# Loading each expert matrix of a mixture-of-experts layer as two transfers of 512 KB

## The chip, the cores and the metric

The kernel runs on one core of a Trainium2 chip. The metric is the device time of one execution, in microseconds (us). Three executions of the kernel before took 1120.4, 1119.38 and 1122.89 us; their median, 1120.4 us, is what the changed kernel is compared with. A profile of one further execution shows when each engine and each DMA queue was busy. The engines are TensorE (PE, with its weight loads as PEld), VectorE (DVE), ScalarE (ACT), GpSimd (POOL) and SyncE (SP); sixteen DMA engines move data between HBM and the core's SBUF.

## The reference, cut to what matters

The layer is a decoder layer: two attention mixers, then a shared expert and 64 routed experts on 512 tokens of 1024 features, each token going to 8 experts. All is float32. The change touches the routed experts alone:

```python
def moe_ffn(h, w_router, router_bias, w_gate_e, w_up_e, w_down_e, w_gate_s, w_up_s, w_down_s):
    scores = jax.nn.sigmoid(h @ w_router)
    _, top_idx = lax.top_k(scores + router_bias, TOP_K)
    ...                                   # gates: normalised scores of the chosen experts, times 2.5
    def block(args):
        xb, gb = args
        hg = jnp.einsum('td,edf->tef', xb, w_gate_e)      # (64, 1024, 256)
        hu = jnp.einsum('td,edf->tef', xb, w_up_e)        # (64, 1024, 256)
        hmid = jax.nn.silu(hg) * hu * gb[..., None]
        return jnp.einsum('tef,efd->td', hmid, w_down_e)  # (64, 256, 1024)
    ...
    return routed + swiglu(h, w_gate_s, w_up_s, w_down_s)
```

The three matrices of an expert are 1 MB each, so 64 experts are 192 MB, and each is read once.

## The kernel before

The attention part and the dense products take the first 440 us or so. Then come four tiles of the shared expert and the 64 routed experts, one after another. An expert takes only the tokens that chose it, in a tile of up to 96 slots.

**The work of one expert.** POOL gathers the expert's token rows from HBM into SBUF by an indirect DMA (L596) and, two experts later, adds its result rows into the output in HBM by another indirect DMA, the scatter (L602). Both are on DMA queue 0, in one order, with a small `turn` operation (L592) ahead of each. PE transposes the gathered rows (L1849), multiplies them by the gate and up matrices (L1821, 24 products of 128x512) and, after the nonlinearity, by the down matrix (L1835, 12 products). For precision each operand is split into a high and a low part: ACT makes the high part of gate and up in four chunks (L953) and of down in two halves (L903), DVE the low parts (L1433, L1444). ACT also copies the transposed rows (L962), applies silu (L913), and copies the result out of PSUM into the y buffer that the scatter reads (L921).

**What orders it.** All engines run the experts in one fixed order and meet through semaphores. A scatter waits until the one before has landed (`scattered`, 16 for each). There are two y buffers, so ACT's copy of a result waits until the scatter two before has landed; in ACT's order the copies of the next expert's weights stand around it. There are four weight slots (`wgu`, `wd`, in the tensors `arena` and `arena_x`).

**The loads.** SP issues all weight loads on DMA queue 1, in `load_w` (L495 to L500). Its loop (L537 on) does for expert k: wait until DVE has made the low parts of gate and up of expert k - 4, whose slot is taken; load gate and up; wait until the down matrix of expert k - 4 is split; load down. Source and destination of a load are 128 partitions with 8 KB each, contiguous on both sides: eight rows of 256 numbers for gate and up, two of 1024 for down. ACT waits on the load's own semaphore (`w_in_sem`) before it splits a matrix, with the count that `lands` gives.

Of the kernel before, what the change touches and what calls it, by code (L numbers as in the profile page):

```python
# [50 lines left out]
def layer(nc, x, g_mix, w_in, q_norm_a, k_norm_a, q_norm_b, k_norm_b, rel_bias, b_forget, w_gate, b_gate,  # L51
# [4 lines left out]
    E, D, F = w_gate_e.shape  # L56
    N = x.shape[1]
    x_rows, out_rows = x[0], out[0]
    NT, ND, NF = N // P, D // P, F // P
# [5 lines left out]
    HALF = ND // 2  # L65
    RING = ND + HALF
    ROUNDS = -(-N // SLOTS)
    SH = NT
# [81 lines left out]
    with ctx:  # L150
# [3 lines left out]
        def sem(name):  # L154
            return ctx.enter_context(nc.semaphore(name))
# [161 lines left out]
        w_in_sem = [[sem(f"w_slot{n}_{k}") for k in "gud"] for n in range(4)]  # L317
# [27 lines left out]
        def after(eng, s, n):  # L345

            if not isinstance(n, int) or n > 0:
                eng.wait_ge(s, n)

        def lands(k, per, slot):  # L350

            if isinstance(k, int):
                return per * (k // 4 + 1)
            return (k - slot) * (per // 4) + per
# [39 lines left out]
        def _(sp):  # L394
# [72 lines left out]
            for w in range(2):  # L467
                for h in range(2):
                    src = bass.AP(share_dram, (2 * w + h) * NG * N, [[0, HEAD_DIM], [N, NG], [1, N]])
# [25 lines left out]
            def load_w(n, k, e):  # L495

                t = (w_gate_e, w_up_e, w_down_e)[k]
                src = t[bass.ds(e, 1)].rearrange("o (p j) f -> p (o j) f", p=P)
                dst = (wgu[n][:, 0], wgu[n][:, 1], wd[n])[k]
                sp.dma_start(dst, src).then_inc(w_in_sem[n][k], 16)  # L500


            sp.wait_ge(merged_ready, ND)
# [33 lines left out]
            with sp.Fori(1, E // 4) as m:  # L537
                for n in range(4):
                    k = 4 * m + n
# [109 lines left out]
        def _(act):  # L649
# [250 lines left out]
            def split_wd(slot, h, high=wd_hi):  # L900

                cols = slice(h * 512, (h + 1) * 512)
                return nc.scalar.activation(high[:, :, cols], wd[slot][:, :, cols], ACT.Copy)  # L903
# [8 lines left out]
            def silu_of(n):  # L912
                return nc.scalar.activation(silu[n], psG[n][:, 0:F], ACT.Silu)  # L913

            def copy_midT(n, rows):

                these = held if rows == SLOTS else (lambda t: t)
                return nc.scalar.activation(these(midT[n][0]), these(psM[:, 0:NF * P].rearrange("p (j s) -> p j s", j=NF)), ACT.Copy)

            def copy_y(n, h):  # L920
                return nc.scalar.activation(y[n][:, h * 512:(h + 1) * 512], psY[h][:], ACT.Copy)  # L921

            def silu_i(it, n):
                act.wait_ge(gu_psum, it + 1)
                after(act, mid_ready, it - 1)
                silu_of(n).then_inc(silu_ready, 1)

            def y_i(it, n):
                after(act, scattered, 16 * (it - SH - 1))
                for h in range(2):  # L930
                    act.wait_ge(y_psum, 2 * it + h + 1)
                    copy_y(n, h).then_inc(y_ready, 1)

            def midT_i(it, n, rows):
                act.wait_ge(midT_psum, it + 1)
                after(act, y_psum, 2 * (it - 1))
                copy_midT(n, rows).then_inc(midT_hi, 1)

            def wd_i(it, slot):
                act.wait_ge(w_in_sem[slot][2], lands(it - SH, 16, slot))  # L940
                for h in range(2):
                    act.wait_ge(y_psum, 2 * it - 1 + h)
                    split_wd(slot, h).then_inc(wd_hi_ready, 1)

            def gu_hi_k(k, slot, c):

                for g in range(2):
                    act.wait_ge(w_in_sem[slot][g], lands(k, 16, slot))
                if c < CHUNKS - 1:
                    after(act, gu_part, (CHUNKS - 1) * (k - 1) + c + 1)  # L950
                else:
                    act.wait_ge(gu_psum, SH + k)
                nc.scalar.activation(gu_hi[c].rearrange("p g j c -> p g (j c)"),  # L953
                                     wgu[slot][:, :, PER * c:PER * (c + 1), :].rearrange("p g j c -> p g (j c)"), ACT.Copy).then_inc(gu_hi_ready, 1)

            def xT_hi_k(k):
                act.wait_ge(xT_psum, k + 1)
                act.wait_ge(gu_psum, SH + k)
                if isinstance(k, int) and k == 0:
                    act.wait_ge(y_ready, 4)  # L960
                for c in range(2):
                    nc.scalar.activation(these_rows(k)(xT_hi[:, c * HALF:(c + 1) * HALF, :]), these_rows(k)(turned_rows(c)), ACT.Copy).then_inc(xT_hi_ready, 1)  # L962

            def keep_idx(k, u):
                act.wait_ge(idx_ready, k + 1)
                after(act, scattered, 16 * (k - 3))
                nc.scalar.activation(idxs[u][:], idxg[u][:], ACT.Copy).then_inc(idx_kept, 1)

            def step(it, n, slot, more=True):
                k = it - SH  # L970
                keep_idx(k, slot)
                if more:
                    for c in range(CHUNKS - 1):
                        gu_hi_k(k + 1, (slot + 1) % 4, c)
                silu_i(it, n)
                if not more:

                    act.wait_ge(w_in_sem[slot][2], lands(k, 16, slot))
                    for h in range(2):
                        split_wd(slot, h, last_hi).then_inc(wd_hi_ready, 1)  # L980
                    midT_i(it, n, SLOTS)
                    y_i(it - 1, 1 - n)
                    return
                if more:
                    xT_hi_k(k + 1)
                    gu_hi_k(k + 1, (slot + 1) % 4, CHUNKS - 1)
                y_i(it - 1, 1 - n)
                midT_i(it, n, SLOTS)
                wd_i(it, slot)
# [39 lines left out]
            with act.If(more > 0):  # L1029
                with act.Fori(0, more * E) as it:  # L1030
                    act.wait_ge(o_gu, it + 1)
                    silu_of(0).then_inc(o_silu, 1)
                    act.wait_ge(w_in_sem[0][2], 4 * E + 16 * it + 16)
                    split_wd(0, 0)
                    split_wd(0, 1).then_inc(o_wd_hi, 1)
                    act.wait_ge(o_midT_psum, it + 1)
                    copy_midT(0, SLOTS).then_inc(o_midT_hi, 1)
                    act.wait_ge(o_y_psum, it + 1)
                    copy_y(0, 0)
                    copy_y(0, 1).then_inc(o_y, 1)  # L1040
# [544 lines left out]
        def _(pe):  # L1585
# [221 lines left out]
            def gate_up(n, rows, lhs, slot):  # L1807
                for j in range(ND):
                    last = nc.tensor.matmul(psG[n][0:rows, :].rearrange("s (g c) -> s g c", g=2), lhs[:, j, 0:rows], wgu[slot][:, :, j, :], start=(j == 0), stop=(j == ND - 1))  # L1809
                return last  # L1810
# [28 lines left out]
            def find_slots(n, e):  # L1839

                for t in range(NT):
                    last = nc.tensor.matmul(psI[:, 0:6], onehot[n][:, t, :], table[:, t, bass.ds(e, 1), :].rearrange("p a b -> p (a b)"),
                                            start=(t == 0), stop=(t == NT - 1))
                return last

            def transpose_rows(slot):
                for j in range(ND):
                    c = j % HALF * P
                    last = nc.tensor.transpose(psT[j // HALF][:, c:c + P], xg[slot][:, j::ND], ident)  # L1849
                return last  # L1850
# [84 lines left out]
            with pe.If(more > 0):  # L1935
                pe.wait_ge(scattered, 16 * E)
                with pe.Fori(0, more * E) as it:
                    nc.tensor.matmul(psM[0:1, 0:1], ident_b[:, 0:1], ident_b[:, 0:1], start=True, stop=True).then_inc(o_free, 1)
                    pe.wait_ge(o_onehot, it + 1)
                    find_slots(0, it % E).then_inc(o_idx_psum, 1)  # L1940
                    pe.wait_ge(o_gathered, 16 * it + 16)
                    transpose_rows(0).then_inc(o_xT_psum, 1)
                    pe.wait_ge(o_xT, it + 1)
                    for k in range(2):
                        pe.wait_ge(w_in_sem[0][k], 4 * E + 16 * it + 16)
                    gate_up(0, P, xT_all, 0).then_inc(o_gu, 1)
                    pe.wait_ge(o_mid, it + 1)
                    transpose_mid(0, P).then_inc(o_midT_psum, 1)
                    pe.wait_ge(o_midT, it + 1)
                    pe.wait_ge(o_wd, it + 1)  # L1950
                    down(0, 0, P)
                    down(0, 1, P).then_inc(o_y_psum, 1)
                    pe.wait_ge(o_y, it + 1)
# [55 lines left out]
```

## Time and profile before

| | us |
|---|---|
| median of three executions | 1120.4 |
| the profiled execution | 1125.33 |
| its span, from the first to the last instruction | 1123.3 |
| PE busy | 1089.0 (97%) |
| DVE busy | 881.5 (78%) |
| ACT busy | 738.1 (66%) |
| POOL busy | 326.3 (29%) |
| time of queue 1's packets (SP's loads), share of 16 engines | 57.3% |
| time of queue 0's packets (gathers and scatters) | 12.8% |

Busy shares are averages over the whole span; the attention part and the expert part have different limits. The DMA share is the summed time of the packets over that of sixteen engines, so it passes 100% where the times of two packets on one engine overlap. A matmul's recorded time is longer than the step to the next one, since matmuls are pipelined.

### The profile page before, as it was taken

Reading aid. Unit: us, or ns where it says so; the run is one execution under the profiler, and the core shown is the slowest. Engines: PE = TensorE matmul, PEld = TensorE weight load, DVE = VectorE, ACT = ScalarE, POOL = GpSimd, SP = SyncE. Lnnn points to the kernel's source line nnn. Section 1 sums busy time; section 2 is a strip of 40 time slices with the busy share of each in tenths; the row PEclk is TensorE's granted clock in tenths of the full one; section 3 lists DMA queues with packets and bytes.
Section 4 is the critical chain, followed back from the end, with each engine's and each line's share of the span. In section 5 each row is a group of like instructions: output and inputs, shape, how many; then the busy total and the mean of one; then the engine's idle time right before and its main releaser. Section 6 shows DMA issues by size and latency. Waiting matters only on the chain.

```text
span 1123.3 us, 19070 instructions
## 1 busy us (share of the span) xinstructions
PE 1089.0 (97%) x5809; PEld 894.5 (80%) x5809; DVE 881.5 (78%) x1405; ACT 738.1 (66%) x1304; POOL 326.3 (29%) x293
## 2 busy tenths in 40 slices
PE   7999999999999999999999999999999999999995
PEld 6789978777777887478888788888888788888884
DVE  6544385578766835589999999999998999999993
ACT  5434465444446422268888888888888888888883
POOL 1221021000000001126336633333344545534543
PEclk9999999999999999999999999999999999999998
DMA  7243211421522185459999999999999999999962
GB/s 245 77 110 111 81 52 63 150 76 48 159 77 95 62 341 209 171 229 400 374 383 377 376 376 392 381 371 369 375 374 376 380 365 369 375 382 376 376 202 36
DMA packets 69704, 284.69 MB, mean 253 GB/s; under 512 B 16611, under 2 KB 19179, under 8 KB 44700
## 3 DMA queue, kind: packets, MB, share of 16 engines
q1 hardware_dynamic: 51228, 250.50, 57.3%
q0 software_dynamic: 18432, 33.61, 12.8%
q8 instruction: 26, 0.43, 0.2%
q14 instruction: 18, 0.15, 0.0%
HBM read 279.79 MB, written 37.81 MB: 283 GB/s over the span
## 4 chain that ended last, share of the span: by engine, by line
DMA 49%; PE 32%; DVE 7%; issue 5%; POOL 3%; ACT 2%; POOLq 1%; SPq 0%; ACTq 0%; DVEq 0%
DMA out<-arena,idxs 48%; PE bank L1647 21%; PE bank L1795 3%; POOL turn L592 2%; PE bank L1591 2%; PE bank L1809 2%; DVE w_lo L1082 1%; ACT arena L782 1%; DMA arena<-in_w_in 1%; DVE gu_parts L1433 1%; PE bank L1703 1%; PE bank L1716 1%; PE bank L1905 1%; ACT w_hi L681 1%; PE bank L1692 1%
## 5 line engine op out<-in xcount | busy, mean ns | idle before, releaser
L1821 PE MATMUL bank<-gu_parts,xT_parts 128*128 128x512 f32 x1280 | 339.0, 395 | 3.3 <-DVE xT_parts L1426 1.6
L1821 PEld LDWEIGHTS bank<-gu_parts,xT_parts 128*128 128x128 f32 x1280 | 235.3, 188 | 51.0 <-DVE xT_parts L1426 2.7
L1835 PE MATMUL bank<-w_lo 128*128 128x512 f32 x804 | 201.5, 399 | 1.0 <-DVE w_lo L1439 1.0
L592 POOL TENSOR_TENSOR turn<-minus_half 16x1 f32<-16x1 f32 x128 | 101.6, 794 | 345.8 <-DMA out<-arena,idxs 292.7
L1835 PEld LDWEIGHTS bank<-w_lo 128*128 128x128 f32 x804 | 146.3, 188 | 29.7 <-DVE w_lo L1439 1.1
L1647 PE MATMUL bank<-w_hi,hT_hi 128*128 128x512 f32 (+1 forms) x320 | 125.0, 391 | 2.3 <-DVE w_lo L1082 2.3
L1647 PE MATMUL bank<-w_hi,hT_lo 128*128 128x512 f32 (+1 forms) x320 | 122.5, 383 | 0.0
L1647 PE MATMUL bank<-w_lo,hT_hi 128*128 128x512 f32 (+1 forms) x320 | 122.1, 382 | 0.0
L602 POOL DMA_INDIRECT out<-arena,idxs x64 | 110.4, 1725 | 26.7 <-issue 23.8
L1433 DVE TENSOR_TENSOR gu_parts<-arena_x,gu_parts 128x1024 fp32r<-128x1024 f32 x96 | 117.0, 1218 | 1.3 <-ACT gu_parts L953 1.2
L1433 DVE TENSOR_TENSOR gu_parts<-arena,gu_parts 128x1024 fp32r<-128x1024 f32 x96 | 117.0, 1219 | 0.0
L596 POOL DMA_INDIRECT arena<-hn_dram,idxg x64 | 103.9, 1623 | 13.9 <-issue 11.2
L921 ACT ACTIVATE arena<-bank 128x512 f32<-128x512 f32 x128 | 73.2, 598 | 51.3 <-DMA out<-arena,idxs 38.8
L1082 DVE TENSOR_TENSOR w_lo<-arena,w_hi 128x512 fp32r<-128x512 f32 (+1 forms) x112 | 69.1, 668 | 46.5 <-ACT w_hi L681 46.5
L953 ACT ACTIVATE gu_parts<-arena_x 128x1024 fp32r<-128x1024 f32 x96 | 101.9, 1062 | 3.3 <-PE bank L1821 3.3
L953 ACT ACTIVATE gu_parts<-arena 128x1024 fp32r<-128x1024 f32 x96 | 101.9, 1061 | 0.4 <-PE bank L1821 0.2
L1821 PE MATMUL bank<-gu_more,xT_parts 128*128 128x512 f32 x256 | 89.4, 390 | 0.0
L681 ACT ACTIVATE w_hi<-arena 128x512 fp32r<-128x512 f32 (+1 forms) x112 | 61.4, 605 | 28.6 <-PE bank L1647 18.2
L566 POOL TENSOR_TENSOR hn_r<-hn_ms,minus_half 128x1 f32<-128x1 f32 x8 | 4.4, 554 | 250.8 <-DVE hn_ms L1058 250.8
L1444 DVE TENSOR_TENSOR w_lo<-arena,w_lo 128x1024 fp32r<-128x1024 f32 x64 | 75.4, 1219 | 0.9 <-ACT w_lo L903 0.9
L1444 DVE TENSOR_TENSOR w_lo<-arena_x,w_lo 128x1024 fp32r<-128x1024 f32 x64 | 75.4, 1220 | 0.6 <-ACT w_lo L903 0.6
L1849 PEld LDWEIGHTS bank<-cst,arena 128*128 128x128 f32 x512 | 66.6, 192 | 11.4 <-DMA arena<-hn_dram,idxg 4.3
(226 smaller groups left out, 1958.4 us busy)
## 6 DMA issues: line engine op xcount, KB each, us to landing
arena<-in_w_gate_e SPq DMA_DIRECT2D x32, 1024.0 KB, 8.9
arena<-in_w_up_e SPq DMA_DIRECT2D x32, 1024.0 KB, 12.3
arena<-in_w_down_e SPq DMA_DIRECT2D x32, 1024.0 KB, 7.4
arena_x<-in_w_gate_e SPq DMA_DIRECT2D x32, 1024.0 KB, 9.0
arena_x<-in_w_up_e SPq DMA_DIRECT2D x32, 1024.0 KB, 12.2
arena_x<-in_w_down_e SPq DMA_DIRECT2D x32, 1024.0 KB, 7.1
arena<-in_w_in SPq DMA_DIRECT2D x14, 1024.0 KB, 5.4
arena<-in_w_gate SPq DMA_DIRECT2D x8, 1024.0 KB, 5.8
```

The source lines that it names most:

```text
L592: nc.gpsimd.tensor_tensor(turn[:], minus_half[0:16, 0:1], minus_half[0:16, 0:1], ALU.add).then_inc(turns, 1)
L596: pool.indirect_dma_start(out=xg[slot], out_offset=None, in_=hn_dram, in_offset=bass.IndirectOffsetOnAxis(idxg[slot][:, 0:1], 0), bounds_c ...
L602: pool.indirect_dma_start(out=out_rows, out_offset=bass.IndirectOffsetOnAxis(idx[:, 0:1], 0), in_=y[slot], in_offset=None, bounds_check=la ...
L681: nc.scalar.activation(split_of(w_hi, c, j), raw_of(c, j), ACT.Copy).then_inc(split_hi, 1)
L921: return nc.scalar.activation(y[n][:, h * 512:(h + 1) * 512], psY[h][:], ACT.Copy)
L953: nc.scalar.activation(gu_hi[c].rearrange("p g j c -> p g (j c)"), wgu[slot][:, :, PER * c:PER * (c + 1), :].rearrange("p g j c -> p g (j ...
L1082: nc.vector.tensor_tensor(split_of(w_lo, c, j), raw_of(c, j), split_of(w_hi, c, j).bitcast(f32), ALU.subtract).then_inc(split_lo, 1)
L1433: nc.vector.tensor_tensor(flat(gu_lo[c]), flat(raw_part), flat(gu_hi[c]).bitcast(f32), ALU.subtract).then_inc(gu_lo_ready, 1)
L1444: return nc.vector.tensor_tensor(low[:, :, cols], wd[slot][:, :, cols], high[:, :, cols].bitcast(f32), ALU.subtract)
L1647: last = nc.tensor.matmul(psD[n % 2][:, 0:chunk_cols(c)], left, right, start=(j == 0 and k == 0), stop=(j == ND - 1 and k == 2))
L1821: last = nc.tensor.matmul(out_, a[:, PER * c + j, :], b[c][:, :, j, :], start=(c == 0 and j == 0 and i == 0), stop=(c == CHUNKS - 1 and j ...
L1835: last = nc.tensor.matmul(psY[h][0:rows, :], midT[n][a][:, j, 0:rows], w[b][:, j, h * 512:(h + 1) * 512], start=(j == 0 and k == 0), stop= ...
```

## The change

A load of a matrix becomes two transfers: the first brings the first half of each partition's rows (four of eight for gate and up, one of two for down), the second the other half. Both add to the same semaphore, so every wait on a load counts 32 where it counted 16. A contiguous run is now 4 KB where it was 8 KB; the bytes are the same. Nothing else changes.

```diff
                 dst = (wgu[n][:, 0], wgu[n][:, 1], wd[n])[k]
-                sp.dma_start(dst, src).then_inc(w_in_sem[n][k], 16)
+                rows = (HALF, HALF, NF // 2)[k]
+                for i in range(2):
+                    sp.dma_start(dst[:, i * rows:(i + 1) * rows], src[:, i * rows:(i + 1) * rows]).then_inc(w_in_sem[n][k], 16)
...
             def wd_i(it, slot):
-                act.wait_ge(w_in_sem[slot][2], lands(it - SH, 16, slot))
+                act.wait_ge(w_in_sem[slot][2], lands(it - SH, 32, slot))
...
                 for g in range(2):
-                    act.wait_ge(w_in_sem[slot][g], lands(k, 16, slot))
+                    act.wait_ge(w_in_sem[slot][g], lands(k, 32, slot))
...
-                    act.wait_ge(w_in_sem[slot][2], lands(k, 16, slot))
+                    act.wait_ge(w_in_sem[slot][2], lands(k, 32, slot))
```

Two more waits, in the branch for experts with more than 96 tokens (ACT and PE, `8 * E + 32 * it + 32` in place of `4 * E + 16 * it + 16`), follow the same rule.

On SP, the loop over the experts holds four of them; this is one, before. The names are destination and source, with the elements of the transfer (`ISA` is a wait or a register operation):

```order
L500 ISA
L500 DMA arena_x<-in_w_gate_e 128x2048
L500 DMA arena_x<-in_w_up_e 128x2048
L500 DMA arena_x<-in_w_down_e 128x2048
L541 ISA
```

The same expert in the changed kernel:

```order
L502 ISA
L502 DMA arena_x<-in_w_gate_e 128x1024
L502 ISA
L502 DMA arena_x<-in_w_gate_e 128x1024
L502 DMA arena_x<-in_w_up_e 128x1024 x2
L502 DMA arena_x<-in_w_down_e 128x1024 x2
L543 ISA
```

Each load has become two of half the size, in the same order, with one more register operation; the order on the other engines is as it was.

## Rows read from the trace of the kernel before

**Rows 1.** The page: span in 40 equal slices, busy tenths.

```profile
PE   7999999999999999999999999999999999999995
DMA  7243211421522185459999999999999999999962
```

**Rows 2.** The page: the chain that ended last, by engine, then by line.

```profile
DMA 49%; PE 32%; DVE 7%; issue 5%; POOL 3%; ACT 2%; POOLq 1%; SPq 0%; ACTq 0%; DVEq 0%
DMA out<-arena,idxs 48%; PE bank L1647 21%; PE bank L1795 3%; POOL turn L592 2%; PE bank L1591 2%; PE bank L1809 2%; DVE w_lo L1082 1%; ACT arena L782 1%; DMA arena<-in_w_in 1%; DVE gu_parts L1433 1%; PE bank L1703 1%; PE bank L1716 1%; PE bank L1905 1%; ACT w_hi L681 1%; PE bank L1692 1%
```

**Rows 3.** Stretches: length, busy PE, PEld, DVE, ACT, POOL; clock, DMA share, GB/s.

```profile
600.00:1000.00 400.00, 393.98 (x2038) 330.09 (x2039) 378.59 (x531) 339.85 (x532) 178.94 (x163) 1.00 1.02 375
1070.00:1123.00 53.00, 40.22 (x193) 32.95 (x191) 32.54 (x40) 32.42 (x52) 21.64 (x17) 0.92 0.43 104
```

**Rows 4.** Waits from 600 to 1000 us: total, times, longest.

```profile
POOL turn L592 <- DMA out<-arena,idxs: 191.7, 40, 8.0
ACT arena L921 <- DMA out<-arena,idxs: 28.5, 28, 2.4
DVE w_lo L1439 <- ACT w_lo L918: 20.8, 31, 2.2
...
PE bank L1849 <- DMA arena<-hn_dram,idxg: 2.7, 3, 1.5
```

**Rows 5.** The same waits, of SP's DMA queue.

```profile
SPq L500 <- DVE w_lo L1444: 331.3, 41, 9.8
```

**Rows 6.** PE in order of time: first gate and up products of single experts.

```profile
482.90 1.39 PE L1821 MATMUL bank<-gu_parts,xT_parts 128*128 128x512 f32 x5 [0.21 <-issue]
...
659.63 1.62 PE L1821 MATMUL bank<-gu_parts,xT_parts 128*128 128x512 f32 x6
...
669.16 1.61 PE L1821 MATMUL bank<-gu_parts,xT_parts 128*128 128x512 f32 x6
...
1098.60 1.17 PE L1821 MATMUL bank<-gu_parts,xT_parts 128*128 128x512 f32 x4
```

**Rows 7.** DMA packets from 442 to 454 us, expert loads alone.

```profile
DMA packets 692, 5.12 MB, mean 427 GB/s; under 512 B 68, under 2 KB 68, under 8 KB 68
q1 hardware_dynamic: 691, 5.10, 101.0%
```

**Rows 8.** The same from 326 to 327 us: w_proj_b, runs of 4 KB.

```profile
DMA packets 117, 0.41 MB, mean 414 GB/s; under 512 B 16, under 2 KB 16, under 8 KB 117
q1 hardware_dynamic: 117, 0.41, 101.6%
```

**Rows 9.** The same from 496.5 to 497.5 us: stores of out, 4 KB.

```profile
DMA packets 98, 0.40 MB, mean 401 GB/s; under 512 B 0, under 2 KB 0, under 8 KB 98
q1 hardware_dynamic: 98, 0.40, 102.4%
```

**Rows 10.** The same from 600 to 1000 us, by queue.

```profile
q1 hardware_dynamic: 17601, 128.13, 78.9%
q0 software_dynamic: 11734, 21.78, 22.6%
```

**Rows 11.** Scatters (L602), issue to landing: from 600 to 1000 us.

```profile
DMA to landing us min/median/max: 7.1/8.9/10.7
```

**Rows 12.** Scatters from 1080 to 1120 us, after the last load.

```profile
DMA to landing us min/median/max: 4.7/4.9/5.6
```

**Rows 13.** POOL in order of time: one scatter and the next.

```profile
1060.02 1.59 POOL L602 DMA_INDIRECT out<-arena,idxs  x1 [0.51 <-POOL turn L592]
...
1069.05 0.18 POOL L592 TENSOR_TENSOR turn<-minus_half 16x1 f32<-16x1 f32 x1 [6.09 <-DMA out<-arena,idxs]
1069.74 2.46 POOL L602 DMA_INDIRECT out<-arena,idxs  x1 [0.51 <-POOL turn L592]
```

**Rows 14.** SP's DMA queue in order of time: last gate, up and down loads.

```profile
1065.60 0.34 SPq L500 DMA_DIRECT2D arena<-in_w_gate_e  x1
1066.03 0.38 SPq L500 DMA_DIRECT2D arena<-in_w_up_e  x1
1074.11 0.33 SPq L500 DMA_DIRECT2D arena<-in_w_down_e  x1
```

**Rows 15.** The up load issued at 1066.03 us, issue to landing.

```profile
DMA to landing us min/median/max: 12.6/12.6/12.6
```

**Rows 16.** ACT in order of time: first copy of the last expert's gate and up.

```profile
1091.46 1.06 ACT L953 ACTIVATE gu_parts<-arena 128x1024 fp32r<-128x1024 f32 x1
```

More of the change, by code:

```diff
@@ L1032, in _ @@
                     silu_of(0).then_inc(o_silu, 1)
-                    act.wait_ge(w_in_sem[0][2], 4 * E + 16 * it + 16)
+                    act.wait_ge(w_in_sem[0][2], 8 * E + 32 * it + 32)
                     split_wd(0, 0)
@@ L1944, in _ @@
                     for k in range(2):
-                        pe.wait_ge(w_in_sem[0][k], 4 * E + 16 * it + 16)
+                        pe.wait_ge(w_in_sem[0][k], 8 * E + 32 * it + 32)
                     gate_up(0, P, xT_all, 0).then_inc(o_gu, 1)
```

## The prediction

> **What bounds the kernel now.** I read the page first: PE and DMA are both at nine tenths or more from the middle of the span to just before its end [rows 1], so the experts are the part that matters, and two resources may bind there. The chain that ended last is DMA for 49%, nearly all of it scatters [rows 2]. The stretches make this sharper: from 600 to 1000 us the sixteen DMA engines have a share of 1.02 and PE is busy 394 of 400 us; after 1070 us the share falls to 0.43 [rows 3]. Then the waits: POOL waits for scatters 40 times, ACT 28 times (28.5 us), and behind ACT's late copy DVE waits 20.8 us; PE itself waits three times for a late gather. No engine waits for a weight load [rows 4]. SP, which issues the loads, is held by DVE 331.3 us in 41 times [rows 5], which is 8.1 us per expert: loads go out as slots come free, and arrive early.
>
> PE's own order gives the floor. Two experts in a row start their gate and up products at 659.63 and 669.16 us, 9.53 us apart, with PE full between. From the first expert at 482.90 to the last at 1098.60 us there are 63 steps, 9.77 us in the mean [rows 6]. So PE is held back 0.24 us per expert, 15.3 us in all, and that is all that can be won before PE itself decides.
>
> What holds it back is DMA. A scatter takes 8.9 us to land while loads run [rows 11] and 4.9 us after the last load [rows 12]. The next is issued 0.69 us after the landing at 1069.05 us (a turn and the issue) [rows 13], so the scatters alone make a cycle of 9.6 us, a shade over PE's 9.53. They are slow because the DMA engines are full. The loads moved 128.13 MB from 600 to 1000 us [rows 10]; at 3.146 MB an expert that is 40.7 experts, one per 9.82 us, with DMA full all the time. The balance holds by itself: a load backlog slows the scatter, the scatter slows ACT and so DVE, and DVE's progress releases the next loads. The packets' time per byte sets the pace here, and the change makes every load packet half as long.
>
> **What the change costs.** An expert's 3.146 MB are 384 packets of 8 KB, 24 on each DMA engine; they become 48 of 4 KB. From 442 to 454 us expert loads run alone: 5.10 MB is 623 packets of 8 KB, in 101.0% of 16 x 12 us, so 311 ns each, the 68 small ones included [rows 7]. The nearest rows for 4 KB are the loads of w_proj_b, also from HBM into SBUF and also back to back: 117 less 16 small, 101 packets in 101.6% of 16 us, 161 ns each [rows 8]. Two of these are 322 ns, 11 ns more than one of 8 KB. The stores of out give 98 packets in 102.4% of 16 us, 167 ns, so 23 ns more for two [rows 9]; they go the other way, so I take that as the upper end. The lower end is below nothing: in the expert part a packet of 8 KB takes 323 ns (78.9% of 6400 us over 15641 packets [rows 10]), 12 ns more than alone, and shorter packets beside the scatters might lose that stretch. So the cost lies between -12 and +23 ns for each 8 KB, and I take 11, from the loads.
>
> That is 24 x 11 ns = 0.26 us of DMA time per expert. The three extra completions on each engine are among the small packets already counted in these quotients.
>
> How much of it reaches the end? The loads of 60 experts (all but the four that fill the slots first) go through the full stretch: 60 x 0.26 = 15.8 us. The loads have a lead to spend first. The last expert's up load is issued at 1066.03 us [rows 14] and lands 12.6 us later [rows 15], at 1078.6; ACT first copies that expert's weights at 1091.46 us [rows 16]. The lead is 12.8 us, so 15.8 - 12.8 = 3.0 us come through. But while the lead is spent, the work of the experts comes nearer to the loads by 12.8/9.82 = 1.3 experts, and so many scatters and gathers more must fit into the stretch where DMA is full. They take 22.6% of 400 us for 40.7 experts [rows 10], 2.2 us each, so 2.9 us more. Sum: +5.9 us.
>
> The same from the other side: if short packets take the scatters off the chain, PE asks for an expert's weights every 9.53 us and DMA delivers every 9.82 + 0.26 = 10.08. The lead loses 0.55 us per expert and is gone after 23; 23 steps of 9.53 and 40 of 10.08 are 622.4 us against 615.7, +6.7 us. From then on ACT waits at its first copy of an expert for the load, a wait that is nowhere in the profile now. Behind that copy in ACT's order stand silu, the transposed rows, the y copy and the down split, and DVE and PE wait for these.
>
> **What costs nothing.** SP issues six transfers for three; one takes 0.33 to 0.38 us [rows 14], so about 1.1 us more per expert. It is hidden in SP's 8.1 us of waiting, and on the queue by the packets already there (a load takes 12.6 us to land [rows 15]). Without that cover it would be 1.1 us in each expert, 66 us. The counts of 32 in place of 16 wait for the same bytes. The loads before 498 us are not late for anyone I can see, and PE, DVE and ACT run what they ran.
>
> **Forecast.** The profiled execution would go from 1125.33 to 1131.2 us, its span from 1123.3 to 1129.2. The median of the runs is 4.9 us under that execution; the same step on it gives 1120.4 + 5.9 = 1126 us.
>
> **The rivals.** Faster: the scatter and the gather get through sooner. Each of their packets now stands beside packets of 311 to 323 ns [rows 7, 10], then beside half of that; if half of the 4.0 us between rows 11 and rows 12 goes, the scatter cycle falls to 7.6 us and PE runs at its floor. For that DMA must also deliver at 9.53 us per expert. If the 12 ns stretch goes (0.29 us per expert) and the split itself costs nothing, it does, just: 9.82 - 0.29 = 9.53. Then all of the 15.3 us is won, 1105 us. For it speaks that the scatter chain is 48% of the span [rows 2]; against it, that DMA has no free time [rows 3], so that what the scatter gains the loads lose. It decides below 6.9 ns for each 8 KB: 60 x 24 x 6.9 ns = 9.9 us is what the lead (12.8, less 2.9) takes up.
>
> On this point the Trainium skill has a rule, in "DMA: Bandwidth & Descriptors", section on queues, rings and completion order: each DMA engine goes round between the queues that have work, one packet at a time. By it halving the load packets halves what a scatter's packet waits for, the condition of this rival. The trace agrees that scatters are slower beside loads (8.9 against 4.9 us [rows 11, 12]) but not yet that the packets' length is the cause.
>
> No difference: the cost is 4.5 to 9.3 ns and the lead takes it up within 3.4 us either way (2.4 ns x 24 x 60 is 3.4 us); about 1120 us. Much slower: the price of the stores, 23 ns, 60 x 0.55 = 33 us, less 12.8, plus 2.9: 1143 us.
>
> Fixed cost: every transfer could cost a time of its own, and six would then cost more than three. The four loads of w_proj_b, 512 KB each, keep the engines at 101.6% [rows 8], so none shows between transfers on one queue. If each of the 180 further transfers lost the 0.38 us of its issue [rows 14], it would be 68 us, 1188 us.
>
> The Trainium skill, again in "DMA: Bandwidth & Descriptors", section on bandwidth, says to batch DMAs to 1 MiB or more and gives some 2 us as the fixed part of a transfer (section on the anatomy of one DMA). By that, three more transfers an expert would be 6 us, and 360 us over 60 experts, if they ran one behind the other; rows 8 speak against it.
>
> **How the numbers follow.** The forecast (11 ns, DMA full) has 0.50, and its own range, 8 to 17 ns, is 1122 to 1135 us. Faster has 0.22, no difference 0.17, much slower 0.10, fixed cost 0.01. A measurement here tells about 0.3% from no change, 3.4 us, so 1117 to 1123.8 us is the same; of the forecast 0.06 lies in it. That makes 0.22 faster, 0.23 the same, 0.55 slower. The range of 8 in 10 reaches into the faster case and part of the much slower one: 1109 to 1138 us.
>
> **What would show it.** The DMA share stays at 1.0 in the expert part and GB/s falls from 375 by about 2%; packets of 4 KB take about 161 to 167 ns there; scatters land in 7 to 8 us, not 8.9. The up loads take longer and longer to land through the part, from 12 towards 25 us, and ACT's first copy (L953) waits for in_w_gate_e or in_w_up_e late in it. PE's steps are 9.53 us in the first third and about 10.1 at the end. I am wrong if the steps stay at 9.53 to the end, if the loads still land in 12 us, or if the DMA share falls below 0.97.

## The result, and the profile after

The changed kernel takes 1112.74 us (median of 7 executions, 1110.41 to 1113.64) where the kernel before takes 1121.41 us (7 executions, 1116.65 to 1125.38). The ratio is 0.992, 95% interval 0.9902 to 0.9938: faster by 0.8%, where 1126 us, slower by 0.5%, was forecast. The profiled execution took 1113.49 us, its span 1111.5, which is 11.8 us shorter than before.

All line numbers from `load_w` on are two higher than before. The page first, PE and DMA in 40 slices, then the chain that ended last, by engine and by line:

```profile
PE   7999999999999999999999999999999999999995
DMA  7233312421532093649999999999999999999972
...
PE 78%; DMA 8%; DVE 7%; ACT 2%; issue 2%; POOL 1%; SPq 0%; POOLq 0%; ACTq 0%; DVEq 0%
PE bank L1823 27%; PE bank L1649 21%; PE bank L1837 13%; DMA out<-arena,idxs 8%; PE bank L1851 4%; PE bank L1797 3%; PE bank L1593 2%; PE bank L1811 2%; DVE w_lo L1084 1%; PE bank L1831 1%; ACT arena L784 1%; DMA arena<-in_w_in 1%; DVE gu_parts L1435 1%; PE bank L1705 1%; PE bank L1718 1%
```

DMA is as full as it was [rows 1], but the scatters have left the chain: 8% where they were 48% [rows 2]. The expert part is now PE's own products. The stretch from 600 to 1000 us says the same (length, busy PE, PEld, DVE, ACT, POOL, clock, DMA share, GB/s):

```profile
600.00:1000.00 400.00, 400.00 (x2099) 338.56 (x2099) 389.49 (x547) 350.30 (x546) 180.51 (x168) 1.00 1.03 381
```

PE is busy all 400 us, not 394, and DMA moves 381 GB/s, not 375 [rows 3]. The waits of the same stretch (total, times, longest), with SP's in the second fence and SP's from 900 to 1000 us in the third:

```profile
POOL turn L594 <- DMA out<-arena,idxs: 200.4, 42, 5.9
...
ACT arena L923 <- PE bank L1837: 19.0, 42, 0.5
```

```profile
SPq L502 <- DVE w_lo L1446: 176.1, 35, 6.5
```

```profile
SPq L502 <- DVE w_lo L1446: 6.4, 4, 3.4
```

ACT's copy of the result (L923) now waits for the product and no longer for a scatter [rows 4], and POOL's longest wait fell from 8.0 to 5.9 us. SP waited 331 us in this stretch before [rows 5] and waits 176 now; taken by 100 us from 600 on it is 69.1, 68.4, 39.0 and 6.4 us, and none after 1000. The loads fall behind: their lead is being spent. Where SP no longer waits, the issue itself is slow; SP's queue in order of time, late in the part (one line is the two halves of a matrix):

```profile
971.51 6.20 SPq L502 DMA_DIRECT2D arena_x<-in_w_up_e  x2
...
1060.89 2.14 SPq L502 DMA_DIRECT2D arena<-in_w_up_e  x2
1063.12 3.99 SPq L502 DMA_DIRECT2D arena<-in_w_down_e  x2
```

PE's order of time, the first products of the first three experts and of the last:

```profile
483.19 1.63 PE L1823 MATMUL bank<-gu_parts,xT_parts 128*128 128x512 f32 x6 [0.21 <-issue]
...
493.56 1.62 PE L1823 MATMUL bank<-gu_parts,xT_parts 128*128 128x512 f32 x6
...
504.82 1.39 PE L1823 MATMUL bank<-gu_parts,xT_parts 128*128 128x512 f32 x5
...
1086.11 1.16 PE L1823 MATMUL bank<-gu_parts,xT_parts 128*128 128x512 f32 x4
```

63 steps in 602.92 us are 9.57 us each, against 9.77 [rows 6]: 12.8 us won of the 15.3 that stood above the floor. The rest is the first two steps, 10.37 and 11.26 us, which are (0.84 + 1.73) 2.6 us over it. And DMA's queues, first from 600 to 1000 us, then from 442 to 454 us, where loads run alone (packets, MB, share of 16 engines):

```profile
q1 hardware_dynamic: 35734, 130.11, 81.5%
q0 software_dynamic: 12096, 22.42, 21.8%
```

```profile
DMA packets 1332, 4.88 MB, mean 407 GB/s; under 512 B 144, under 2 KB 144, under 8 KB 1331
...
q1 hardware_dynamic: 1331, 4.86, 101.8%
```

Here is the puzzle. Alone, 4 KB packets are slower than those of 8 KB: 407 against 427 GB/s [rows 7], and 1.018 x 192 us over 1187 packets is 164.7 ns, two of them 329 against 311 ns, +18. Beside gathers and scatters they move more: 130.11 MB are 41.4 experts, one per 9.67 us, against 9.82 [rows 10].

### The profile page after: what moved, and what is told of

Read it like the earlier page. It is cut to its first block, busy times and chain, and to the rows that moved or that the text cites. A ratio compares the mean times of both kernels' runs of the same rounds, so it can differ in the third digit from the quotient of the medians.

```text
span 1111.5 us, 19502 instructions
## 1 busy us (share of the span) xinstructions
PE 1083.2 (97%) x5809; PEld 893.8 (80%) x5809; DVE 882.9 (79%) x1405; ACT 738.5 (66%) x1304; POOL 324.2 (29%) x293
## 4 chain that ended last, share of the span: by engine, by line
PE 78%; DMA 8%; DVE 7%; ACT 2%; issue 2%; POOL 1%; SPq 0%; POOLq 0%; ACTq 0%; DVEq 0%
PE bank L1823 27%; PE bank L1649 21%; PE bank L1837 13%; DMA out<-arena,idxs 8%; PE bank L1851 4%; PE bank L1797 3%; PE bank L1593 2%; PE bank L1811 2%; DVE w_lo L1084 1%; PE bank L1831 1%; ACT arena L784 1%; DMA arena<-in_w_in 1%; DVE gu_parts L1435 1%; PE bank L1705 1%; PE bank L1718 1%
## 5 line engine op out<-in xcount | busy, mean ns | idle before, releaser
L604 POOL DMA_INDIRECT out<-arena,idxs x64 | 126.3, 1974 | 17.4 <-PE bank L1851 8.5
L1084 DVE TENSOR_TENSOR w_lo<-arena,w_hi 128x512 fp32r<-128x512 f32 (+1 forms) x112 | 69.1, 667 | 46.8 <-ACT w_hi L683 46.8
L955 ACT ACTIVATE gu_parts<-arena_x 128x1024 fp32r<-128x1024 f32 x96 | 101.5, 1057 | 4.4 <-PE bank L1823 1.8
L955 ACT ACTIVATE gu_parts<-arena 128x1024 fp32r<-128x1024 f32 x96 | 101.5, 1057 | 3.1 <-DMA arena<-in_w_up_e 2.0
L923 ACT ACTIVATE arena<-bank 128x512 f32<-128x512 f32 x128 | 76.5, 600 | 29.3 <-PE bank L1837 28.3
L598 POOL DMA_INDIRECT arena<-hn_dram,idxg x64 | 83.9, 1311 | 12.2 <-issue 7.1
L568 POOL TENSOR_TENSOR rnorm<-mean,minus_half 128x8 f32<-128x8 f32 x20 | 32.8, 1639 | 146.5 <-DVE mean L1159 146.5
```

Source lines behind the costliest of these rows:

```text
L598: pool.indirect_dma_start(out=xg[slot], out_offset=None, in_=hn_dram, in_offset=bass.IndirectOffsetOnAxis(idxg[slot][:, 0:1], 0), bounds_c ...
L604: pool.indirect_dma_start(out=out_rows, out_offset=bass.IndirectOffsetOnAxis(idx[:, 0:1], 0), in_=y[slot], in_offset=None, bounds_check=la ...
L1084: nc.vector.tensor_tensor(split_of(w_lo, c, j), raw_of(c, j), split_of(w_hi, c, j).bitcast(f32), ALU.subtract).then_inc(split_lo, 1)
```

## The experiments

The theory at first: it is the length of the load packets, not the number of transfers, and it acts through the scatters. Rivals: two transfers in place of one matter as such; DMA did not bind at all, and SP's waits show that the scatter loop did. Ratios are to the kernel before.

**One transfer, runs of 4 KB.** The slots are laid out in halves, so that a single transfer has runs of 4 KB (down of one slot of four stays at 8 KB).

```diff
-                for i in range(2):
-                    sp.dma_start(dst[:, i * rows:(i + 1) * rows], src[:, i * rows:(i + 1) * rows]).then_inc(w_in_sem[n][k], 16)
+                    dst, src = gu_halves[n][:, :, k].rearrange("p a j c -> p a (j c)"), src.rearrange("p (a j) f -> p a (j f)", a=2)
...
+                sp.dma_start(dst, src).then_inc(w_in_sem[n][k], 16)
```

> One transfer per matrix as before, but with runs of 4 KB: the slot's layout in SBUF keeps the two halves of a partition's rows apart (47 of 48 down and gate/up loads in four experts' twelve; the down load of one slot in four stays at 8 KB). Theory A, the packets' length does it: as the changed kernel, ratio 0.992 (0.990 to 0.994), PE steps at 9.53 us up to the last experts, q1 packets of about 164 ns, scatters in order every 9.57 us. Theory B, the number of transfers does it (an earlier completion of the first half, a boundary between transfers at which the scatter gets in): as before, ratio 1.000, mean PE step 9.77 us.

Measured: 1114.33 us, ratio 0.9923 (0.9897 to 0.9949). Its queues, its scatters from issue to landing and its SP's waits, from 600 to 1000 us:

```profile
q1 hardware_dynamic: 32474, 130.61, 81.3%
q0 software_dynamic: 12084, 22.42, 21.8%
```

```profile
DMA to landing us min/median/max: 7.8/8.5/9.8
```

```profile
SPq L505 <- DVE w_lo L1449: 295.5, 42, 7.8
```

The gain is there with three transfers an expert, so it is the packets' length. Scatters (the second fence) land in 8.5 us, where they took 8.9 [rows 11]. SP's waits (the third) tell the two kernels apart all the same: 295.5 us here against 176.1 with six transfers. With three, the loads hardly fall behind; PE is at its floor in both, so the time doesn't show it.

**Two transfers, runs of 8 KB**: the halves are the partitions 0 to 63 and 64 to 127.

```diff
-                    sp.dma_start(dst[:, i * rows:(i + 1) * rows], src[:, i * rows:(i + 1) * rows]).then_inc(w_in_sem[n][k], 16)
+                    sp.dma_start(dst[i * P // 2:(i + 1) * P // 2], src[i * P // 2:(i + 1) * P // 2]).then_inc(w_in_sem[n][k], 16)
```

> Two transfers per matrix with runs of 8 KB: the first brings partitions 0 to 63, the second 64 to 127. Theory A (packets' length): as before, ratio 1.000 within 0.003, mean PE step 9.77 us, unless the halves of the partitions load the DMA engines or their ports unevenly, which would show as load packets well over 323 ns and a slower kernel. Theory B (number of transfers): as the changed kernel, ratio 0.992.

Measured: 1316.17 us, in six executions that lie far apart (1273.9 to 1361.9). Its packets from 600 to 1000 us:

```profile
DMA packets 21579, 103.40 MB, mean 258 GB/s; under 512 B 7141, under 2 KB 7141, under 8 KB 10782
...
q1 hardware_dynamic: 13496, 88.46, 85.1%
```

In transfers into 64 partitions a packet of 8 KB takes 504 ns (85.1% of 6400 us over 21579 - 10782 = 10797), where in whole transfers it takes 323. That is the exception that the expectation named, so the run says nothing on the question; the run with one transfer settles it from the other side.

**Four transfers, runs of 2 KB.**

```diff
-                for i in range(2):
+                for i in range(4):
+                    part = (lambda t: t[:, 2 * i:2 * i + 2]) if k < 2 else (lambda t: t[:, i // 2, i % 2 * (D // 2):(i % 2 + 1) * (D // 2)])
```

> Four transfers of 256 KB per matrix, runs of 2 KB. If a shorter packet keeps helping the scatter and costs nothing: at PE's floor, ratio 0.990 to 0.992. If each packet has a cost of its own, as the loads of w_in with 2 KB runs suggest (packets of about 90 ns, four of them 360 against 323 for one of 8 KB), DMA needs 24 x 37 ns = 0.9 us more per expert than before, 10.5 us or so against PE's 9.53; the lead of 12.8 us is gone after some 15 experts and the end comes some 30 to 45 us after the changed kernel's: ratio 1.02 to 1.03, PE steps 9.53 at first and 10.3 or more later, ACT waiting for in_w_up_e.

Measured: 1137.16 us, ratio 1.0137 (1.0108 to 1.0166). Queues and a wait, 600 to 1000 us:

```profile
q1 hardware_dynamic: 68053, 123.92, 83.6%
q0 software_dynamic: 11808, 21.88, 21.4%
```

```profile
ACT gu_parts L955 <- DMA arena<-in_w_up_e: 27.0, 15, 2.5
```

Here is the state that the prediction had described for 4 KB: DMA delivers an expert per 10.15 us, the lead is gone, and ACT waits for loads. It comes one halving later, and costs less than the 1.02 to 1.03 expected of it.

**Less to load, 8 KB.** First, down brings only the partitions 0 to 63; then, whole transfers, but from the fifth expert on none for the up matrix of every second expert.

```diff
-                    load_w(n, 2, k)
+                    load_w(n, 2, k, P // 2)
```

> The kernel before, where the loads of the down matrix from the fourth expert on bring only partitions 0 to 63 (the other half of the products uses an older expert's numbers), so 2.5 MB per expert in place of 3, still in runs of 8 KB. If full DMA engines were what held the scatters and so PE back (theory A needs that): PE steps of 9.53 us, ratio 0.988 to 0.992, as the changed kernel or a little under it. If the length of the packets ahead of a scatter matters whatever the load is: steps still over 9.65 us, ratio 0.995 to 1.0.

```diff
-                    load_w(n, 1, k)
+                    if n % 2 == 0:
+                        load_w(n, 1, k)
```

> The kernel before, where the up matrix of every second expert isn't loaded from the fifth expert on (the slot keeps an older one), so 2.5 MB per expert in the mean, all in runs of 8 KB over 128 partitions. If full DMA engines hold the scatters and so PE: steps of 9.53 us, ratio 0.988 to 0.992. If the length of the packets ahead of a scatter matters whatever the load is: steps over 9.65 us, ratio 0.995 to 1.0.

Measured: the first 1168.92 us, ratio 1.0431 (1.0397 to 1.0466): a sixth fewer bytes and slower, the cost of 64 partitions again, so it doesn't answer its question. The second 1110.34 us, ratio 0.990 (0.988 to 0.992); its stretch, and SP's waits:

```profile
600.00:1000.00 400.00, 400.00 (x2096) 338.49 (x2096) 389.49 (x547) 350.01 (x546) 176.22 (x169) 1.00 0.94 330
```

```profile
SPq L500 <- DVE w_lo L1445: 339.4, 42, 8.4
```

With 8 KB packets and DMA at 0.94, PE is at its floor, and SP waits as long as before. So a lighter load on DMA frees PE with packets as long as before: it was DMA's load that held PE back, through the scatters, and SP's waits were no sign that DMA had time to spare.

**Less to compute, 8 KB and 4 KB.** 12 of the 36 products of an expert are left out, and most of the low part of the down matrix, so that PE decides less.

```diff
-                        for i, (a, b) in enumerate(((xT_hi, gu_hi), (xT_hi, gu_lo), (xT_lo, gu_hi))):
+                        for i, (a, b) in enumerate(((xT_hi, gu_hi), (xT_hi, gu_lo))):
...
-                    for k, (a, b) in enumerate(((0, 0), (0, 1), (1, 0))):
+                    for k, (a, b) in enumerate(((0, 0), (1, 0))):
```

> The kernel before with less computing in the routed experts: one of three terms of the gate and up products and one of the down products left out, and the low part of the down matrix made for an eighth of its columns; loads, gathers and scatters as they are. PE's floor falls to 9.53 - 12 x 0.226 = 6.8 us, so DMA or the scatters decide. If DMA is full at 9.82 us per expert: no gain, ratio 0.995 to 1.005, and the loads arrive late. If the scatters' cycle decides (landing 8.95 us and 0.7): some 9.65 us per expert, ratio 0.985 to 0.995, with SP still waiting for free slots.

> The changed kernel with the same left out as in the run before. DMA alone then sets the pace with 4 KB packets. By the prediction's price (11 ns for each 8 KB) it is 0.26 us per expert slower than with 8 KB, 16 us in all, ratio 0.014 higher than the run with 8 KB; by the trace of the changed kernel (130.11 MB in 400 us, 9.67 us per expert) and the same of before (9.82) it is 0.15 us faster, 9 us in all, ratio 0.008 lower.

Measured: 8 KB 1113.54 us, ratio 0.993 (0.991 to 0.9951); 4 KB 1106.11 us, ratio 0.9867 (0.9847 to 0.9887). Queues from 600 to 1000 us, 8 KB and then 4 KB; then SP's wait with 8 KB, and ACT's with 4 KB:

```profile
q1 hardware_dynamic: 17763, 129.32, 78.2%
q0 software_dynamic: 11753, 21.73, 23.2%
```

```profile
q1 hardware_dynamic: 36003, 131.11, 81.7%
q0 software_dynamic: 12057, 22.25, 21.7%
```

```profile
SPq L500 <- DVE w_lo L1444: 320.8, 40, 9.1
```

```profile
ACT gu_parts L955 <- DMA arena_x<-in_w_up_e: 28.1, 21, 2.8
```

Freed of PE, an expert takes 9.73 us with 8 KB and 9.60 with 4 KB. With 8 KB the signs are those that were expected if the scatters' cycle decides (a ratio of 0.985 to 0.995, SP still waiting for slots), and no engine waits for a load. With 4 KB SP waits for no slot and ACT waits for loads, though scatters are still 48% of the chain that ended last. The 4 KB kernel is 7.4 us faster where DMA and the scatters decide, so what the split costs on the whole is below nothing there.

**Half of the change.** Gate and up in halves; then down alone in halves; then down alone in quarters of 2 KB.

```diff
-                rows = (HALF, HALF, NF // 2)[k]
-                for i in range(2):
+                parts = (2, 2, 1)[k]
+                rows = (HALF, HALF, NF)[k]
+                for i in range(parts):
```

> Gate and up in two transfers of 4 KB runs, down in one with runs of 8 KB. In the trace of before the scatters begin while the up load drains, so if the length of the packets right ahead of the scatter is what counts, gate and up alone give all of it: ratio 0.992, and loads that fall behind less. If every load packet counts alike, two thirds of the gain: ratio 0.995.

```diff
+                parts = (1, 1, 2)[k]
```

> The down load alone in two transfers with runs of 4 KB; gate and up as before, in one with runs of 8 KB. Gate and up halves alone gave nothing (ratio 1.002). The down load is issued while the scatter's and gather's packets are being served, so its packets are the ones that stand between them. If that is what counts: all of the gain, ratio 0.990 to 0.993, with the time of the loads as in the kernel before, so that SP keeps waiting for slots (some 8 us per expert). If all load packets have to be short together: ratio 0.997 to 1.002.

```diff
+                for i in range((1, 1, 4)[k]):
```

> The down load alone in four transfers with runs of 2 KB, gate and up in one with runs of 8 KB. If the packets between those of the scatter count: PE at its floor, ratio 0.989 to 0.993, in spite of 2 KB runs that cost 1.4% when all loads have them. If the pace is set by the time that all load packets take: 8 more packets of 8 KB turned into 32 of 2 KB at 37 ns each are 0.3 us per expert, ratio 1.00 to 1.01.

Measured: 1122.21 us, ratio 1.0017 (1.0002 to 1.0032); 1138.58 us, 1.0131 (1.0097 to 1.0164); 1149.69 us, 1.0245 (1.0216 to 1.0275). The whole change, run beside the last two, again gave 1113.03 us, 0.9908 (0.9882 to 0.9934), as expected of it:

> The changed kernel as it is, beside the two runs with the down load alone on the same chip: ratio 0.992 (0.990 to 0.994). It is the yardstick for whether they are faster than all loads in halves; a lead of 2 to 4 us is expected if the late loads at its end are avoided.

Queues of the second, down alone in halves, and its ACT's wait, 600 to 1000 us:

```profile
q1 hardware_dynamic: 22771, 124.73, 79.3%
q0 software_dynamic: 11331, 21.00, 22.0%
```

```profile
ACT arena L924 <- DMA out<-arena,idxs: 68.8, 38, 3.1
```

The parts don't add up: one gives nothing, the other costs 1.3%, both together gain 0.8%. None of the three came out as either branch of its expectation had it. With down alone in halves the load packets take longer (79.3% of 400 us for 39.6 experts, 8.00 us each, against 7.75 before), and queue 0's no less (2.22 us). In all three the scatters stay as slow as before: 8.8, 8.9 and 9.3 us from issue to landing in the median, and no engine waits for a load. Why is not settled.

**With and without the scatter beside it.** More of the computing is left out (12 products stay of 36, and half of the splitting of gate and up), so that the transfers set the pace; in the first two a scatter adds 16 slots only. Then the same with whole scatters.

```diff
-                        for i, (a, b) in enumerate(((xT_hi, gu_hi), (xT_hi, gu_lo), (xT_lo, gu_hi))):
+                        for i, (a, b) in enumerate(((xT_hi, gu_hi),)):
...
-                pool.indirect_dma_start(out=out_rows, out_offset=bass.IndirectOffsetOnAxis(idx[:, 0:1], 0),
-                                        in_=y[slot], in_offset=None, bounds_check=last_row, oob_is_err=False,
+                pool.indirect_dma_start(out=out_rows, out_offset=bass.IndirectOffsetOnAxis(idx[0:16, 0:1], 0),
+                                        in_=y[slot][0:16], in_offset=None, bounds_check=last_row, oob_is_err=False,
```

> Loads of 8 KB in one transfer, as before. Left out, so that the transfers and not the engines set the pace: of the 36 products of an expert the 24 with a low part, half of the splitting of gate and up and most of the low part of down; and a scatter adds only the first 16 slots of an expert. Theory (the scatter turns the sign): DMA's need per expert is 24 x 311 ns / 1.010 = 7.4 us of loads and about 0.7 us of gathers and the short scatter, 8.1 us, some 1.65 us less than the 9.73 us of the run with shortened compute and 8 KB: 1113.5 - 60 x 1.65 = about 1015 us. Where another engine decides first it is more, and then this pair tells nothing. Rival (4 KB is better wherever two queues share the engines): about the same or slower than its pair with 4 KB.

> The same with loads of 4 KB in two transfers, and the same left out. Theory: alone, two 4 KB packets take 329 ns / 1.018 = 323 ns where one of 8 KB takes 308, so 24 x 15 ns = 0.37 us more per expert than its pair with 8 KB, over 60 experts 22 us slower, if DMA sets the pace in both. Rival: faster than its pair, by the 7 us that 4 KB gained with the whole scatters.

> The same shortened compute, loads of 8 KB, whole scatters. Both theories: the pace of DMA with 8 KB beside scatters, about 9.7 us per expert as in the earlier run with less shortened compute, 1113 us, SP still waiting; if the scatter loop and not DMA had set that run's pace, a few us less.

> The same shortened compute, loads of 4 KB, whole scatters. Both theories: about 9.6 us per expert, 1106 us, some 7 us faster than its pair with 8 KB, so that the sign of the difference is the opposite of the pair with few scattered rows (theory) or the same (rival).

Measured, few scattered rows: 8 KB 1027.63 us (1026.96 to 1029.76), 4 KB 1038.01 us (1036.96 to 1039.69), so 4 KB is 10.4 us **slower**. Whole scatters: 8 KB 1107.23 us (1106.09 to 1112.15), 4 KB 1100.75 us (1100.01 to 1101.7), so 4 KB is 6.5 us **faster**. Queues from 600 to 900 us, in this order:

```profile
q1 hardware_dynamic: 15655, 113.99, 90.5%
q0 software_dynamic: 6275, 11.13, 11.2%
```

```profile
q1 hardware_dynamic: 30533, 111.17, 91.9%
q0 software_dynamic: 6130, 10.98, 11.0%
```

```profile
q1 hardware_dynamic: 13359, 97.26, 78.2%
q0 software_dynamic: 8768, 16.31, 23.3%
```

```profile
q1 hardware_dynamic: 27147, 98.85, 82.0%
q0 software_dynamic: 8928, 16.56, 21.4%
```

The sign turns with the rows that are scattered; nothing else differs between the pairs. PE's granted clock doesn't tell a pair apart: 0.83 in both kernels with few rows, 0.79 and 0.78 with whole scatters. With few rows 22 us were expected and half of it came: the packets cost 13 ns more, not the 18 of the loads alone, and lie more densely (table below). The 8 KB kernel with whole scatters (1107.23 us) is 6 us faster than the one with less left out (1113.54 us), the sign that its expectation gave for the scatter loop setting the pace.

The waits from 600 to 900 us show who waits for what: with few rows and 8 KB, then with whole scatters and 8 KB, then with whole scatters and 4 KB. Under each of the latter two stands the chain that ended last, by engine:

```profile
ACT gu_parts L953 <- DMA arena<-in_w_up_e: 36.7, 18, 2.3
```

```profile
POOL turn L592 <- DMA out<-arena,idxs: 183.7, 30, 7.1
PE bank L1849 <- DMA arena<-hn_dram,idxg: 104.1, 31, 4.7
...
DMA 50%; PE 32%; DVE 8%; issue 5%; ACT 2%; POOL 2%; POOLq 1%; SPq 0%; ACTq 0%; DVEq 0%
```

```profile
POOL turn L594 <- ACT arena L923: 133.2, 23, 6.4
...
ACT gu_parts L955 <- DMA arena<-in_w_up_e: 52.0, 16, 3.8
...
SPq 41%; PE 34%; DVE 9%; DMA 6%; issue 5%; ACT 4%; POOL 1%; ACTq 0%; DVEq 0%; POOLq 0%
```

With whole scatters and 8 KB, POOL, PE and ACT wait for queue 0 in nearly every expert (scatters alone are 49% of the chain), and nothing waits for a load. With 4 KB the scatter lands earlier (8.2 us in the median, not 8.9), POOL mostly waits for ACT instead, and ACT waits for the loads, whose issue on SP's queue is now the longest part of the chain. With few rows ACT waits for loads at either length. So shorter packets, for all loads, help where queue 0 is waited for and hurt where the loads are; the runs with packets of two lengths do not fit this.

**The account.** For each pair, from the rows above and [rows 10]: q1's MB over 3.146 is the number of experts; the stretch over it is us per expert; a queue's share times the stretch over it is the time of its packets per expert; the two shares together are how densely that time is laid on the engines.

| 8 KB, then 4 KB | us per expert | loads' packets | queue 0's packets | shares |
|---|---|---|---|---|
| before, after | 9.82, 9.67 | 7.75, 7.88 | 2.22, 2.11 | 101.5%, 103.3% |
| less to compute | 9.73, 9.60 | 7.61, 7.84 | 2.26, 2.08 | 101.4%, 103.4% |
| still less, whole scatters | 9.70, 9.55 | 7.59, 7.83 | 2.26, 2.04 | 101.5%, 103.4% |
| still less, few rows scattered | 8.28, 8.49 | 7.49, 7.80 | 0.93, 0.93 | 101.7%, 102.9% |

With few rows scattered the split costs 0.31 us of packets per expert (13 ns per 8 KB), queue 0 gives nothing back, and the denser laying gives back a third. With whole scatters it costs 0.13 to 0.24 us, queue 0's packets need 0.11 to 0.22 us less, and two more points of share are worth 0.17 us. So the split moves DMA time from queue 0 to the loads. DMA has next to no gaps either way: counted from the packets' times, from 600 to 900 us, in the two traces with still less to compute and whole scatters, the number of packets in flight falls short of sixteen by 0.6% with 8 KB and by 0.1% with 4 KB. The rest of the two points is overlap. The table divides the pace; it does not by itself say what causes what.

## Why the prediction was wrong

**What bounds the kernel: right.** DMA held PE back through the scatters; with less to load, PE went to its floor. At most 15.3 us were to be won, and 12.8 came.

**The price of a packet: right as far as it went.** 11 ns for each 8 KB were taken. The packets cost 5 ns more in the changed kernel (0.13 us over 24), 10 ns in the two pairs with less to compute, 13 ns without most of the scatters, 18 ns alone.

**The step that failed** is what this price was added to: "DMA delivers every 9.82 + 0.26 = 10.08". It put the price of the loads' packets on the pace as if nothing else changed on a full engine. Even at the 5 ns that they cost in the changed kernel that would be 9.95. Measured: 9.67, and 9.60 or 9.55 with less to compute. The 9.82 was the pace at which the scatters let the experts go, not one at which anybody waited for loads; the prediction had seen that itself ("No engine waits for a weight load"), and the 8 KB kernels with less to compute show it. Two terms were missing, both of the size of the one that was counted: queue 0's own packets get shorter when they stand beside short ones (2.22 to 2.11 us per expert, and 2.26 to 2.04 with still less to compute), and packets overlap more, which the share above 1.00 shows. The share had been read as "full", but a full engine is full at 1.02 as at 1.03, and 1.7% of 9.8 us is 0.17 us per expert, 10 us over 60. The signs were there: 323 ns for an 8 KB packet beside scatters against 311 alone, named as the lower end of the price and then not taken.

**The lead: right in kind.** PE asks every 9.53 us, DMA delivers every 9.67; the lead shrinks by 0.14 us an expert, not 0.55. SP's waits fall to nothing by 1000 us, and ACT waits for loads 0.2 us before that and 2.8 us after. The loads fell behind just as the experts ran out; with one transfer of 4 KB runs they hardly did. That the steps would grow to 10.1 us in the last two thirds was wrong: after the first two steps the mean is 9.53 us to the end, which the prediction had named as a sign that it is wrong. That 1112.74 us lies in its range of 1109 to 1138 us is due to the part of the range that reached into the rival, not to its mechanism.

**The rivals.** "Faster" named the place (the scatters leave the chain, PE at its floor) and was given 0.22. Its conditions were not met as stated: the split was not free, and the scatter did not lose half of its 4.0 us beside loads. POOL's order of time shows it (a scatter, then the turn that waits for it):

```profile
808.13 1.59 POOL L604 DMA_INDIRECT out<-arena,idxs  x1 [0.16 <-issue]
...
816.16 0.21 POOL L594 TENSOR_TENSOR turn<-minus_half 16x1 f32<-16x1 f32 x1 [4.54 <-DMA out<-arena,idxs]
816.86 2.06 POOL L604 DMA_INDIRECT out<-arena,idxs  x1 [0.49 <-PE bank L1851]
...
825.36 0.54 POOL L594 TENSOR_TENSOR turn<-minus_half 16x1 f32<-16x1 f32 x1 [4.53 <-DMA out<-arena,idxs]
```

8.03 and 8.50 us from a scatter to the next turn, where it was 9.03 [rows 13] (over the experts from 600 to 1000 us the medians are 8.6 and 9.1); with the 0.70 us to the next scatter that is 8.7 and 9.2 us, under PE's 9.53, where 9.72 was over it. Half a microsecond was enough, since the cycle had stood just above the floor. The Trainium skill's rule that an engine goes round between its queues one packet at a time ("DMA: Bandwidth & Descriptors", section on queues, rings and completion order) gave the right sign: halved load packets help exactly where whole scatters stand beside them (6.5 us) and not where few rows do (-10.4 us). That this rule is the cause no run shows, and the size that the rival took for it did not come: of the 4.0 us that a scatter loses beside loads, 0.4 went with one transfer of 4 KB runs and 0.7 in the 4 KB kernel with still less to compute, not half.

"Fixed cost" is refuted at the size that it was given (68 us): six transfers (ratio 0.992) and three with nearly the same packets (0.9923) can't be told apart. A small cost is not excluded, since PE's floor hides it: SP's waits, 176.1 against 295.5 us, show that six spend more of the lead. The Trainium skill's advice to batch to 1 MiB or more (same page, section on bandwidth, on transfers issued by GpSimd) made no difference to the time here: on a queue of SP's that is never empty, transfers of 512 KB did as well as transfers of 1 MB with runs of 4 KB. "Much slower" came with 2 KB, not with 4 KB.

**What stays open** is why packets of two lengths on the load queue are worse than 4 KB for all, and mostly worse than 8 KB for all, by which step of an engine the scatter's packets get shorter, and what of the lost lead is due to the number of transfers. For none of these was a run made that tells causes apart.

## What to carry to other kernels

When two queues share DMA engines that are full, don't price a packet's length from a stretch in which its queue runs alone: the same 4 KB packets lost 5% alone and gained 1.6% beside scatters, and shares of 1.02 and 1.03, both full, differ by what this change was worth. Ask which of the two queues the engines wait for: time that moves from that queue to the other is a gain, until the other is waited for. Look at whether a latency chain (here scatter to scatter) stands just above the floor of the busiest engine; then half a microsecond decides. And try one length for all loads: changing it for some gained nothing or cost time.

## What the runs showed of the hardware

- Per engine, alone on the queue, loads of 8 and 4 KB runs took 311 and 165 ns a packet; beside gathers and scatters 323 and 164, with 2 KB runs 88 ns (83.6% of 6400 us over 123.92 MB / 2 KB = 60,508).
- Loads into 64 partitions were far slower than their bytes: 504 ns for a packet of 8 KB and 258 GB/s in the stretch, against 323 ns and 375 GB/s with 128 partitions; the fastest of six executions took 1273.9 us.
- A sixth fewer bytes, by half of the partitions in one matrix of three, made the kernel 4.3% slower.
- SP's issue of the two halves of a matrix, some 0.8 us while it still waits for slots (0.81 to 0.85 around 605 us), takes up to 6.2 us late in the part, where it waits for none.
